# Projecting the unnormalised residual, taking the experts' last turns out of the loop, and moving the semaphore clears

### What is the reference?

```python
def first_block(...):
    ...
    x_mid = x + g1 * y
    h2 = modulate(rmsnorm(x_mid, norm_ffn[l]), sh2, sc2)
    f = hierarchical_moe(tokens, ...)          # 512 tokens, 32 experts, two per token
    x = x_mid + g2 * f[:B * N].reshape(B, N, D)
    return rmsnorm(x, final_norm)

def hybrid_mixer(x, w_in, b_f, pool_w, pool_scale, w_out):
    h = x @ w_in                               # 1024 x (512 u, 512 q, 512 k, 512 v, 8 forget logits)
    pool_out = pool_mixer(u, pool_w, pool_scale)
    attn_out = forgetting_attention(q, k, v, f_logit + b_f)
    return jnp.concatenate([pool_out, attn_out], axis=-1) @ w_out

def second_block(x, ...):
    mix = hybrid_mixer(x, ...)
    x = layer_norm(ALPHA * x + mix, ln1_g[l], ln1_b[l])
    hid = jnp.square(jax.nn.relu(x @ w_mlp1[l]))
    return layer_norm(ALPHA * x + hid @ w_mlp2[l], ln2_g[l], ln2_b[l])
```

### What was edited?

The second stage splits x times the final norm's gain, without the root mean square, and projects that. The scale 1/rms (a row over tokens) is multiplied in when VectorE reads a tile from PSUM; for v, tokens lie on partitions and four tiny matmuls turn the row into a column. The sum of squares is added up on VectorE and takes one ones matmul instead of four. x itself is normalised by VectorE in the first eight steps of attention. ScalarE scales the first of the two expert rows. The forget logits become three fp32r matmuls a chunk instead of one fp32.

The experts' loop runs one turn less, and the last two blocks are written out behind it without the gate, up, gather and loads of blocks that are not there. The mixer's semaphores are cleared by GpSimd inside the experts' stage; those of the experts are not cleared, as their names stay in use to the end.

```diff
         @block.gpsimd  # experts' stage
+            for s in past_sems:
+                pool.sem_clear(s)
...
-            with pe.Fori(0, pairs) as i:
+            with pe.Fori(0, last) as i:
...
+            pe.wait_ge(xlo_done, 2 * last + 2)
+            for h in range(2):
+                pe.wait_ge(lo_done, RAW + unit(last, 0, h) + 1)
+                gate_like(bank[3][:], 1, unit_slot(0, h)[1], h).then_inc(unit_used, 1)
+            transpose_act(0, 2 * last)
+            for h in range(2):
+                pe.wait_ge(lo_done, RAW + unit(last, 0, 2 + h) + 1)
+                gate_like(bank[4][:], 1, unit_slot(0, 2 + h)[1], h).then_inc(unit_used, 1)
+            pe.wait_ge(alo_done, 2 * last + 1)
+            pe.wait_ge(y_s, 2 * last + 1)
...
         @block.scalar  # second stage
+            for t in range(TC):
+                act.wait_ge(y_landed[t], 32)
+                act.activation(f_rows[:, t, :], f_rows[:, t, :], ACT.Identity, scale=gates[:, t, 0:1])\
+                   .then_inc(f0_ready, 1)
+            act.wait_ge(side_landed, 32)
+            act.activation(wf_hi[:], w_forget[:], ACT.Copy).then_inc(wfhi_done, 1)
+            first_hi(0)
             for c in range(KC):
                 act.wait_ge(xf_ready, c + 1)
+                act.activation(x_hi[:, c, :], x[:, c, :], ACT.Identity, scale=vec["final_norm"][:, c:c + 1])\
+                   .then_inc(xhi_done, 1)
                 act.activation(sq[:, c, :], x[:, c, :], ACT.Square).then_inc(sq_ready, 1)
-            first_hi(0)
             first_hi(1)
+            first_hi(2)
             act.wait_ge(var_ready, 1)
             act.activation(rstd[:], rstd[:], ACT.Sqrt).then_inc(std_ready, 1)
-            for c in range(KC):
-                act.wait_ge(x_ready, c + 1)
-                act.activation(x_hi[:, c, :], x[:, c, :], ACT.Copy).then_inc(xhi_done, 1)
+            first_hi(3)
...
-            for n in range(WOVEN // 2):
-                read_tile(2 * n)
-                read_tile(2 * n + 1)
-                first_hi(n + 2)
+            for n in range(4, WOVEN // 2 + 2):
+                first_hi(n)
...
         @block.vector
+            split_lo(0, 0)
...
+            for c in range(KC + 1):
+                if c < KC:
+                    dve.wait_ge(ft_ready, c + 1)
+                    dve.scalar_tensor_tensor(out=x[:, c, :], in0=bank[c][:], scalar=mod_col[:, 40 + c:41 + c],
+                                             in1=x[:, c, :], op0=ALU.mult, op1=ALU.add).then_inc(xf_ready, 1)
+                if c:
+                    dve.wait_ge(xhi_done, c)
+                    dve.scalar_tensor_tensor(out=x_lo[:, c - 1, :], in0=x[:, c - 1, :],
+                                             scalar=vec["final_norm"][:, c - 1:c],
+                                             in1=x_hi[:, c - 1, :].bitcast(F32), op0=ALU.mult, op1=ALU.subtract)\
+                       .then_inc(xlo_done, 1)
+            split_lo(1, 1)
+            for p in range(4):
+                square_pair(0, p)
...
+            split_lo(2, 2)
+            dve.wait_ge(ssq_ready, 1)
+            dve.tensor_scalar(rstd[:], bank[5][:], 1.0 / D, NORM_EPS, ALU.mult, ALU.add).then_inc(var_ready, 1)
+            dve.wait_ge(std_ready, 1)
+            dve.reciprocal(rstd[:], rstd[:]).then_inc(rstd_ready, 1)
...
+            for t in range(4):
+                read_tile(t)
+            split_lo(3, 3)
...
         # VectorE, attention
+                if n < KC:
+                    dve.scalar_tensor_tensor(out=x[:, n, :], in0=x[:, n, :], scalar=vec["final_norm"][:, n:n + 1],
+                                             in1=rstd[:], op0=ALU.mult, op1=ALU.mult).then_inc(xn_done, 1)
                 for t in tiles_done_in(n):
-                    if t >= OUT0:
+                    if t < OUT0:
+                        read_tile(t)
+                    else:
                         mixed(t)
...
-        used = mixer_stage(nc, cst, x_mid, mod_col, cols, w)
-        zero_semaphores(nc, used)
-        used = moe_stage(nc, cst, x_mid, mod_col, vec, w, dram)
-        zero_semaphores(nc, used)
+        moe_sems = ctx.enter_context(ExitStack())
+        with ExitStack() as mixer_sems:
+            used = mixer_stage(nc, cst, x_mid, mod_col, cols, w, mixer_sems)
+            moe_stage(nc, cst, x_mid, mod_col, vec, w, dram, moe_sems, used)
         second_stage(nc, cst, x_mid, mod_col, vec, w, dram, out)
```

More of the change, by code:

```diff
@@ L41, with mixer_stage @@
 RING = 2
[L44 removed]
+def mixer_stage(nc, cst, x_mid, mod_col, cols, w, sems):
     used = []
@@ L52, in sem @@
         def sem(name):
-            used.append(ctx.enter_context(nc.semaphore("mixer_" + name)))
+            used.append(sems.enter_context(nc.semaphore("mixer_" + name)))
             return used[-1]
@@ L919, in sem @@
         def sem(name):
-            used.append(ctx.enter_context(nc.semaphore("moe_" + name)))
-            return used[-1]
+            return sems.enter_context(nc.semaphore("moe_" + name))
         bank = [ctx.enter_context(nc.psum_tensor(f"moe_bank{i}", [P, 512], F32)) for i in range(8)]
@@ L1070, in _ @@
             sp.wait_ge(experts_done, 1)
-            pairs = sp.value_load(pairs_i[0:1, 0:1], min_val=1, max_val=NB_MAX // 2)
+            last = sp.value_load(last_i[0:1, 0:1], min_val=1, max_val=NB_MAX // 2 - 1)
             first = sp.value_load(exp_i[0:1, 0:1], min_val=0, max_val=31)
@@ L1085, in _ @@
                 expert_unit(4 + n if 4 + n >= RAW else None, (4 + n) % RAW, src, second, n % 2)
-            with sp.Fori(0, pairs) as i:
+            with sp.Fori(0, last) as i:
                 for s in range(2):
@@ L1093, in _ @@
                         expert_unit(unit(i, s + 1, j), unit_slot(s + 1, j)[0], src, later, j % 2)
+            here = sp.value_load(exp_i[0:1, bass.ds(2 * last, 1)], min_val=0, max_val=31)
+            later = sp.value_load(exp_i[0:1, bass.ds(2 * last + 1, 1)], min_val=0, max_val=31)
+            for h in range(2):
+                expert_unit(unit(last, 0, 4 + h), unit_slot(0, 4 + h)[0], wd, here, h)
+            for h in range(2):
+                expert_unit(unit(last, 1, h), unit_slot(1, h)[0], wd, later, h)
         @block.gpsimd
@@ L1118, in _ @@
             pool.wait_ge(h2_stored, 16 * TC)
-            pairs = pool.value_load(pairs_i[0:1, 0:1], min_val=1, max_val=NB_MAX // 2)
+            last = pool.value_load(last_i[0:1, 0:1], min_val=1, max_val=NB_MAX // 2 - 1)
             last_token, last_row = pool.to_reg(SEQ - 1), pool.to_reg(2 * SEQ - 1)
@@ L1135, in _ @@
                 gather_rows(first % 2)
-            with pool.Fori(0, pairs) as i:
+            with pool.Fori(0, last) as i:
                 for s in range(2):
@@ L1154, in _ @@
             for s in range(2):
-                pool.wait_ge(scattered[s], 16 * pairs + 16)
-            pool.wait_ge(gathered[0], 16 * pairs + 32)
-            pool.wait_ge(gathered[1], 16 * pairs + 16)
+                pool.wait_ge(y_s, 2 * last + s + 2)
+                pool.tensor_copy(row_col[s][:], row_i[:, bass.ds(2 * last + s, 1)]).then_inc(pool_step, 1)
+                pool.wait_ge(pool_step, n[0] + 4 * last + s + 1)
+                pool.sem_inc(index_ready, 1)
+                pool.indirect_dma_start(out=dram["y"][:, :],
+                                        out_offset=bass.IndirectOffsetOnAxis(ap=row_col[s][:, 0:1], axis=0),
+                                        in_=y_rows[s], in_offset=None,
+                                        bounds_check=last_row, oob_is_err=False).then_inc(scattered[s], 16)
+            for s in range(2):
+                pool.wait_ge(scattered[s], 16 * last + 32)
+            pool.wait_ge(gathered[0], 16 * last + 32)
+            pool.wait_ge(gathered[1], 16 * last + 16)
         @block.scalar
@@ L1179, in _ @@
             act_e.sem_inc(y_s, 1)
-            pairs = act_e.value_load(pairs_i[0:1, 0:1], min_val=1, max_val=NB_MAX // 2)
+            last = act_e.value_load(last_i[0:1, 0:1], min_val=1, max_val=NB_MAX // 2 - 1)
             def split_hi(i, s, j):
@@ L1212, in _ @@
             split_hi(0, 0, 3)
-            with act_e.Fori(0, pairs) as i:
+            with act_e.Fori(0, last) as i:
                 for s in range(2):
@@ L1231, in _ @@
                     split_hi(i, s + 1, 3)
+            split_hi(last, 0, 4)
+            act_e.wait_ge(unit_used, SPLIT + unit(last, 0, 1) + 1)
+            act_e.wait_ge(act_done, 2 * last + 2)
+            silu(1, 2 * last + 1)
+            act_e.wait_ge(at_ready, 2 * last + 1)
+            act_e.activation(a_hi[0][:], bank[5][:], ACT.Copy).then_inc(ahi_done, 1)
+            split_hi(last, 0, 5)
+            split_hi(last, 1, 0)
+            split_hi(last, 1, 1)
+            act_e.wait_ge(unit_used, SPLIT + unit(last, 0, 5) + 1)
+            act_e.wait_ge(scattered[0], 16 * last + 16)
+            act_e.activation(y_rows[0][:, 0:512], bank[6][:], ACT.Copy)
+            act_e.activation(y_rows[0][:, 512:1024], bank[7][:], ACT.Copy).then_inc(y_s, 1)
```

(165 more changed lines are left out.)

44 lines of the change are left out of this document (10 added, 34 removed).

### What did one profiled run look like?

The page is one execution under the profiler, slowest core; times in us unless marked ns, Lnnn a source line. Parts: engine busy times, 40 slices in busy tenths (PEclk is TensorE's granted clock), DMA queues, the critical chain, the costliest instruction groups (busy, mean ns, idle before and its releaser), DMA issues. The chain is left out here.

```text
span 1797.7 us, 21357 instructions
## 1 busy us (share of the span) xinstructions
PE 1614.6 (90%) x7720; PEld 1321.3 (73%) x7720; DVE 1201.0 (67%) x1436; ACT 856.7 (48%) x935; POOL 192.6 (11%) x173
## 2 busy tenths in 40 slices
PE   7999899979549999999999999367899799999995
PEld 4789677868437888888888888246687488888884
DVE  7788776545358989898888989544455953434346
ACT  2422343352218887878788888313332532323232
POOL 0000000000011232323232333000000000000000
PEclk8999999989758999999999999588999899999998
DMA  8242344413039999999999999514111132323201
GB/s 310 91 141 89 117 141 164 164 50 115 4 131 365 370 368 364 374 371 378 371 368 368 369 364 339 190 53 141 47 48 48 42 99 94 105 94 104 94 24 47
DMA packets 125160, 337.73 MB, mean 188 GB/s; under 512 B 15321, under 2 KB 83033, under 8 KB 99377
## 3 DMA queue, kind: packets, MB, share of 16 engines
q1 hardware_dynamic: 113826, 320.14, 49.5%
q0 software_dynamic: 11280, 16.86, 2.7%
HBM read 341.91 MB, written 20.99 MB: 202 GB/s over the span
## 5 line engine op out<-in xcount | busy, mean ns | idle before, releaser
L1352 DVE TENSOR_TENSOR moe_expert_lo<-moe_expert_raw,moe_expert_hi 128x2048 fp32r<-128x2048 f32 x130 | 295.1, 2291 | 61.3 <-ACT moe_expert_hi L1186 61.3
L1186 ACT ACTIVATE moe_expert_hi<-moe_expert_raw 128x2048 fp32r<-128x2048 f32 x130 | 246.1, 1920 | 27.0 <-PE moe_bank L1451 25.6
L1438 PE MATMUL moe_bank<-moe_expert_lo,moe_x_hi 128*128 128x512 f32 x528 | 209.6, 397 | 0.8 <-DVE moe_expert_lo L1364 0.8
L1440 PE MATMUL moe_bank<-moe_expert_hi,moe_x_hi 128*128 128x512 f32 x528 | 206.7, 391 | 0.0
L1439 PE MATMUL moe_bank<-moe_expert_hi,moe_x_lo 128*128 128x512 f32 x528 | 206.1, 390 | 0.0
L2164 PE MATMUL second_bank<-second_cx_lo,second_c_hi 128*128 128x512 f32 x352 | 141.3, 401 | 34.5 <-DVE second_cx_lo L1916 24.7
L1737 ACT ACTIVATE second_c_hi<-second_c_raw 128x2048 fp32r<-128x2048 f32 x44 | 83.9, 1908 | 125.7 <-PE second_bank L2166 125.7
L749 PE MATMUL mixer_bank<-mixer_h_lo,mixer_w_hi 128*128 128x512 f32 x320 | 130.5, 408 | 11.5 <-DVE mixer_h_lo L533 11.4
L2165 PE MATMUL second_bank<-second_cx_hi,second_c_lo 128*128 128x512 f32 x352 | 139.4, 396 | 0.0
L2166 PE MATMUL second_bank<-second_cx_hi,second_c_hi 128*128 128x512 f32 x352 | 139.0, 395 | 0.0
L1880 DVE TENSOR_TENSOR second_c_lo<-second_c_raw,second_c_hi 128x2048 fp32r<-128x2048 f32 x44 | 100.8, 2293 | 54.8 <-ACT second_c_hi L1737 54.8
(11 more groups left out here) (375 smaller groups left out, 3260.4 us busy)
## 6 DMA issues: line engine op xcount, KB each, us to landing
moe_expert_raw<-in_w_exp_up_dram SPq DMA_DIRECT2D x68, 1024.0 KB, 7.2
moe_expert_raw<-in_w_exp_down_dram SPq DMA_DIRECT2D x64, 1024.0 KB, 7.4
moe_moe_tiles<-in_w_exp_gate_dram SPq DMA_DIRECT2D x33, 1024.0 KB, 7.2
moe_shared<-in_w_exp_gate_dram SPq DMA_DIRECT2D x33, 1024.0 KB
second_c_raw<-in_w_mlp_dram SPq DMA_DIRECT2D x32, 1024.0 KB, 5.4
mixer_raw<-in_w_in_dram SPq DMA_DIRECT2D x18, 1024.0 KB, 5.1
mixer_raw<-in_w_mod_t_dram SPq DMA_DIRECT2D x16, 1024.0 KB, 4.9
second_c_raw<-in_w_in_dram SPq DMA_DIRECT2D x8, 1024.0 KB, 12.1
```

Source lines behind the costliest of these rows:

```text
L1186: act_e.activation(w_hi[q][:], raw[r], ACT.Copy).then_inc(hi_done, 1)
L1352: dve.tensor_tensor(w_lo[q][:], raw[r], w_hi[q][:].bitcast(F32), ALU.subtract)\
L1438: pe.matmul(out, x_hi[s][:, c, :], lo[:, k, :], start=(h == 0 and k == 0), stop=False)
L1440: ins = pe.matmul(out, x_hi[s][:, c, :], hi[:, k, :], start=False, stop=(h == 1 and k == 3))
```

### How long did it take before?

| | |
|---|---|
| median of 3 runs | 1801.0 us |
| the profiled execution, its own time | 1799.56 us |
| its span, granted clock | 1797.7 us, 0.944 |
| PE, DVE, ACT, POOL busy | 1614.6, 1201.0, 856.7, 192.6 us |
| expert gate and up matmuls (L1438, one of three lines) | 528, or 132 units of 4 |
| expert down matmuls (L1449, one of three lines) | 256, or 64 units of 4 |
| start to start of two expert matmuls in the timeline | 0.22 to 0.23 us |
| chain that ended last, by engine | PE 29%, DVE 5%, ACT 1%, DMA 1% |

### Did it help?

Change in run time: -2.6%.

The kernel after takes 1754.44 us, the median of 4 runs (1753.71 to 1755.19), against 1800.83 us (1800.39 to 1801.83) for the kernel before beside it: 46.4 us less, a ratio of 0.9743 with a 95% interval of 0.973 to 0.9755. The profiled execution spans 1752.3 us, 45.4 us less than the one before.

A forecast was written before the change was run, and what follows sets the result against it. In the stretches touched no engine is full; the kernel waits on a serial chain across stage boundaries. Savings 3.5 + 8 + 3.5 + 24 - 3 = 36 us give 1765 us, 1753 to 1782 in 8 of 10 cases.

The forecast's parts named there:

- experts' last turns: Experts' loop end: dropping 48 matmuls (10.9 us) of a block beyond the last, less about 3 us laid open, nets 8 us.
- clears, both boundaries: Mixer to experts and experts to second stage: semaphore clears leave the serial chain, 3.5 us saved at each.
- second stage, with what attention gives back: Second stage: attention begins some 24 us earlier, less 3 us for VectorE's added work inside attention.
- the 3.5 us at the first boundary: Mixer to experts: of 5.3 us, two barriers with clears between, one barrier stays and 3.5 us are saved.
- the forecast's 3.5 us: Experts to second stage, 15.5 us before: the scatter's landing stays, the clears go, saving 3.5 us.
- the open tail: Experts' end: the last block's eviction, transposes and split, until now hidden, lie open and cost about 3 us.
- Second stage, the start: Only add, high part and low part precede a projection matmul; the first expected near 1165 on the old clock, before 1184.55.
- the first weight split would stand ahead of the additions: Second stage's start: this split precedes the additions to x, its raw tile landing after the y rows; no separate size.
- Second stage, up to attention: Attention, which began at 1272.80, should begin some 24 us earlier, though VectorE now reads every projection tile.
- the stall behind the forget gate: Second stage's projection: the 9 us stall there goes as well.
- Attention: 3 us forecast: Inside attention VectorE gets 6 tile reads and 8 normalisations of about 0.7 us; 3 of these 10 us count as loss.
- The feared opposite: Projection and attention: held PSUM banks and VectorE's queue starve PE, giving back everything, 1806 us; slower was given 0.03.

### Why was the prediction right, and where its sizes were off?

The main cause of the 46.4 us, the largest of four, is shown: TensorE no longer waits for a root mean square ahead of the second stage's projection. With the statistics alone put back in front of the first projection matmul the kernel took 1773.45 us instead of 1754.44, 19.0 us more. From the second stage's first load to its first projection matmul are 42.5 us before, 23.7 after, and 43.8 with the statistics put back. The rest are the order at the forget gate in the same stage (8.0 us when done alone in the kernel before), the semaphore clears (9.9 us alone) and the experts' last turns (9.7 us alone). The second stage as a whole gives 26.6 us alone, and the three parts add up to 46.1 us.

**The direction and the parts.** The prediction read the gain from serial waits at stage boundaries, in stretches where no engine is full, and gave 36 us, 1765 us, with a range of 1753 to 1782. The direction and the parts came out; the size did not. Every part was sized too small, so the errors added up to 10 us instead of cancelling, and the measured 1754.44 us lies only 1.4 us inside the range's lower end.

| term | forecast, us | measured alone, us |
|---|---|---|
| clears, both boundaries | 3.5 + 3.5 | 9.9 |
| experts' last turns | 8 | 9.7 |
| second stage, with what attention gives back | 24 - 3 | 26.6 |

**Clears: the 3.5 us at the first boundary was mis-sized.** It assumed that of the 5.3 us between the mixer and the experts some 1.8 us are a barrier that stays. A stage now starts 0.30 us after the last write: nearly the whole gap was clears. Clearing each semaphore twice added 5.26 us for 68 and 3.67 us for 48 semaphores, 0.077 and 0.076 us a clear. At the second boundary the forecast's 3.5 us came near the 3.7 us measured with the clears alone. The other 1.2 of the 9.9 us are not the gaps': the experts' start was 1.3 us shorter in that profile. The number of semaphores, which stands in the code, times such a price would have given the term.

**Experts: the open tail was mis-sized, and a term was left out.** The prediction took 10.9 us for the 48 matmuls of a block that isn't there, and let 3 us come back because the last block's eviction, transposes and split lie open. In the trace the opened wait is 2.07 us, and the stretch from first to last expert matmul fell by 10.3 us. The forecast had no term for the transposes of gathered rows of blocks that aren't there: the trace has 16 fewer (256 instead of 272), some 2 us by an estimate from 1.06 us for eight of them.

**Second stage, the start: right to the microsecond.** The forecast had the first projection matmul near 1165 us, counted on the time axis of the kernel before. It comes 23.67 us after the stage's first load, which on that axis (first load at 1142.02) is 1165.7. The step that the first weight split would stand ahead of the additions holds too: the first addition comes 21.24 us after the first load instead of 16.44, so 4.8 us of the gain are given away there. Moving that split behind the additions wasn't tried.

**Second stage, up to attention: 24 us forecast, 27.7 us measured.** From first load to attention the profile has 130.8 us before and 103.1 after. The forecast counted 19.6 us for the earlier start and 9 us for the stall behind the forget gate, and let some 4.6 us come back because VectorE now reads every projection tile. The start gave 18.9 us, and from the first projection matmul to attention the stretch is 8.8 us shorter, close to the 8.0 us that the order at the forget gate gives by itself. So the reading's cost was set too high. In one place VectorE's added work does show: ahead of the last pooling matmuls TensorE waits longer for VectorE than before (timeline of the kernel before, then of the kernel after; the idle time stands in brackets):

```profile
1269.05 3.75 PE L2227 MATMUL second_bank<-second_c_work 128*128 128x512 f32 x4 [6.38 <-DVE second_cg_lo L1955]
...
1221.57 3.75 PE L2346 MATMUL second_bank<-second_c_work 128*128 128x512 f32 x4 [8.73 <-DVE second_cg_lo L2058]
```

Against these 2.35 us stands the change of the forget logits, for which the forecast had no term: as fp32 products they took 7.0 us before, as three fp32r products a chunk they take about 5.5 us (an estimate from 24 matmuls at a pitch of 0.23 us). What each is worth to the whole kernel was not measured by itself.

**Attention: 3 us forecast, nothing that can be seen.** Six tile reads and eight normalisations of about 0.7 us each, some 10 us, were put into VectorE's queue inside attention. From the start of attention to the first matmul behind it are 107.8 us before and 108.4 after, but 107.8 again with the second stage alone changed and 107.5 with the statistics put back, and both of these run the same code there as the kernel after. The other 1.5 us that the profile after loses behind attention lie in the ones matmuls of the first layer norm, which ran at the lower clock in that execution (granted clock 0.87 from 1353 to 1366 us, against 1.00 in that place before). With the second stage alone changed, attention to the end of the span took 524.9 us, as before, so none of the 2.1 us is laid to the change.

**The feared opposite**, PSUM banks held until the reciprocal is there and TensorE starved, didn't come. The kernel with the statistics put back shows it from the other side: the start that it delayed by 20.0 us cost 19.0 us of kernel time, so here an early start was kept almost in full.

### What carries over to other kernels?

A row scale that commutes with a product need not stand ahead of it: project the raw rows, let the statistics run beside the matmuls, and apply the scale when the tile is read from PSUM; here the start came 20.0 us earlier and the kernel gained 19.0 us of it. That the reading engine needs idle time where the scale lands is argued, not tested. At a stage boundary count the instructions that one engine issues alone: 116 semaphore clears were 8.7 us of gaps in this kernel. The 68 of the mixer, moved beside other work, lengthened nothing that a trace shows; the other 48 were left out. A software-pipelined loop whose last turn works ahead for a block that doesn't exist pays for that block in full; writing the last turns out cost 2.07 us of opened wait against 10.9 us of matmuls.

### What did the runs show of the hardware?

The same small matmuls behind the same gap ran at different clocks in different executions. From the experts' start to their first matmul, with the same code on the path, are 78.0 us with every semaphore cleared twice (a gap of 10.6 us in front), 76.6 us in the kernel before (5.3 us), and behind a gap of 0.30 us 75.3 us with the clears alone moved, 74.8 us after, but 76.9 us with the statistics put back. A longer gap alone therefore doesn't explain a longer start. TensorE's first work there is ones matmuls (windows: us from the start, then length, PE, PEld, DVE, ACT and POOL busy, granted clock, DMA share, GB/s), in the kernel before:

```profile
470.00:483.00 13.00, 5.33 (x8) 2.06 (x8) 7.93 (x9) 6.30 (x11) 0.94 (x5) 0.76 0.12 13
```

in the kernel after:

```profile
466.00:478.00 12.00, 4.25 (x8) 1.19 (x8) 7.64 (x9) 6.21 (x11) 1.04 (x5) 0.94 0.13 15
```

and in the kernel with the statistics put back:

```profile
465.40:477.40 12.00, 5.58 (x8) 1.89 (x8) 6.35 (x7) 6.18 (x10) 1.04 (x5) 0.80 0.13 15
```

In the last two TensorE had stood idle for 3.0 us ahead of these eight, and still they were busy 4.25 us in one and 5.58 us in the other, the slower ones at the lower mean clock. Why the clock fell in one execution and not in the other is open.

The first projection matmuls of the second stage before, after a wait of 14.66 us, and those behind them, in the same view:

```profile
1184.50:1188.40 3.90, 3.85 (x9) 3.12 (x10) 3.90 (x7) 1.26 (x1) 0.00 (x0) 0.50 0.02 4
1188.60:1208.00 19.40, 19.40 (x87) 16.05 (x86) 0.02 (x1) 0.00 (x0) 0.00 (x0) 1.00 0.00 0
```

At a granted clock of 0.50, which is 1.2 GHz, they follow each other every 0.43 us, at 1.00, 2.4 GHz, every 0.22 to 0.23 us. The Trainium skill, "TensorE: Matmul & The Clock Gate", section "Back-to-back issue gap", gives N / 1.2 and N / 2.4 + 2.5 ns for a moving size N as the isolated gap between two matmuls, 0.427 and 0.216 us for N = 512; the trace agrees at the lower clock and has about 0.01 us more at the higher one. For a stream of weight loads and matmuls, which this is, the same section gives about 131 ns at N = 512; the trace doesn't agree, as no matmul of this stream follows the last one in less than 0.22 us.
